# Interleave the first two FFN gate/up chunks with the norms that close the output projection

## The chip, the cores and the metric

The kernel runs on all 8 NeuronCores of one Trainium2 chip, each core on its own prompt and its own 16 decode sequences, with no communication between cores. The metric is device time in microseconds, that of the slowest core. Engines are named as the profile does: PE is TensorE (matmuls; PEld its weight loads), ACT is ScalarE, DVE is VectorE, POOL is GpSimd, SP is SyncE. Each runs its own queue of instructions in the order in which the program issued them, and waits on semaphores for the others.

## The reference, cut to what matters

Four decoder layers; in each, a mixer and a SwiGLU feed-forward network (FFN), both between two RMS norms. The change touches the seam between the two.

```python
def rms_norm(x, g):
    return x * lax.rsqrt(jnp.mean(x * x, axis=-1, keepdims=True) + EPS) * g
...
        x = x + rms_norm(merged @ w_out[l], post_mix_norm[l])     # D_MODEL = 1024
        hf = rms_norm(x, pre_ffn_norm[l])
        f = (jax.nn.silu(hf @ w_gate[l]) * (hf @ w_up[l])) @ w_down[l]   # D_FF = 2816
        x = x + rms_norm(f, post_ffn_norm[l])
```

## The kernel before

Features lie on the 128 partitions, tokens along the free dimension. The tokens are taken in two halves (`s`): the first has 1104 columns in three tiles, `tiles = [(0,80), (80,592), (592,1104)]`, called t0, t1, t2 here; the second has 1024 columns in two tiles of 512, called t0 and t1. Inside a half all four layers run one after the other, so the seam that is changed comes eight times: four times with three tiles, four times with two.

On-chip tensors: `x` is the residual stream (f32, 8 chunks of 128 features), `act` the normed input of a matrix product (bf16, 8 chunks), `F1` (F in the profile) the output of a projection (f32), `H` the FFN's hidden activations (bf16, 11 chunks), `P` the eight PSUM banks, four of which rotate over the matrix products (`mm_bank`) while bank 6 takes the sums of squares. `wsl` is a ring of 8 weight slots (`NRING`); `WS.get` returns a weight unit of 128x1024 and issues the loads of up to 5 more (`AHEAD`) from POOL's queue, each of which waits until PE has read the slot for the last time. All operations are issued through `Sched.op` in the order of the Python program; there is no reordering, so the order of the calls is the order on each engine.

`rms_apply` makes one norm of one tile: for each of 8 chunks ACT squares it (L359) and PE adds it into bank 6 with a matmul against ones (L361), then ACT takes Ln (L364) and Exp (L366) to get `rstd`, then something is applied chunk by chunk. In `postnorm_residual` (called `postf` here) DVE scales F1 into `tmpa`, two buffers (L380), and POOL adds it to x (L382). In `prenorm` (`pref`) DVE writes act (L372).

`tile_outer_phase` runs the output projection: for each tile eight groups of 8 matmuls, copied from PSUM to F1 in turn by ACT (L884) and DVE (L886), with the norms of earlier tiles between them. Its last lines are the seam:

```python
            postf(*tiles[nt - 1])
            if pref is not None:
                if nt >= 2:
                    pref(*tiles[nt - 2])
                pref(*tiles[nt - 1])
```

After it the FFN begins. For each chunk `c` of 11, and each tile, PE makes a gate group and an up group of 8 matmuls each (L345), ACT takes Silu of the gate (L904), DVE multiplies it with the up product into H (L906). Ln and Exp on one side and Silu on the other need different tables on ACT; a switch shows as ACT_TABLE_LOAD.

Of the kernel before, what the change touches and what calls it, by code (L numbers as in the profile page):

```python
# [25 lines left out]
NRING = 8  # L26
# [134 lines left out]
def build_program():  # L161
# [34 lines left out]
    with contextlib.ExitStack() as st:  # L196
# [70 lines left out]
        def pk(i):  # L267
            return ("P", i)
# [68 lines left out]
        def mm_bank():  # L337
            i = rr["mm"]
            rr["mm"] = (i + 1) % 4
            return i  # L340

        def mm_group(out_ap, out_key, terms):
            n = len(terms)
            for j, (lt, rh, rk) in enumerate(terms):
                S.op("pe", lambda e, lt=lt, rh=rh, j=j: e.matmul(out_ap, lhsT=lt, rhs=rh, start=(j == 0), stop=(j == n - 1)),  # L345
                     reads=rk, writes=[out_key], inc=(j == n - 1))

        def akeys(buf, chunks, s, lo_, hi_):
            return [(buf, c, sg) for c in chunks for sg in segs_of(s, lo_, hi_)]
# [20 lines left out]
        def prenorm(l, s, lo_, hi_, gcol):  # L370
            def app(c, rs, rk):
                S.op("dve", lambda e: e.scalar_tensor_tensor(act[:, c, lo_:hi_], x[:, c, lo_:hi_], prm[:, l, gcol + c:gcol + c + 1], rs, ALU.mult, ALU.mult),  # L372
                     reads=akeys("x", [c], s, lo_, hi_) + [rk, "prm"], writes=akeys("act", [c], s, lo_, hi_))
            rms_apply(s, lo_, hi_, x, "x", 8, 0, gcol, l, app)
# [16 lines left out]
                if i >= 1:  # L391
                    pref(*tiles[i - 1])

        def tile_outer_phase(pidxs, tiles, mm_fn, postf, pref):
            last = pidxs[-1]
            ws = [WS.get(p, ahead=min(AHEAD, last - p)) for p in pidxs]
            nt = len(tiles)
            for ti, (lo_, hi_) in enumerate(tiles):
                for half in range(2):
                    for m in range(4 * half, 4 * half + 4):  # L400
                        mm_fn(m, ws[m], lo_, hi_)
                    if half == 0 and ti >= 1:
                        postf(*tiles[ti - 1])
                    if half == 1 and ti >= 2 and pref is not None:
                        pref(*tiles[ti - 2])
            postf(*tiles[nt - 1])
            if pref is not None:
                if nt >= 2:
                    pref(*tiles[nt - 2])
                pref(*tiles[nt - 1])  # L410

        def main_passes():
          for s in range(2):
# [12 lines left out]
              for l in range(DEPTH):  # L426
# [450 lines left out]
                  def mm_out(m, wwk, lo_, hi_):  # L877
                      w, wk = wwk
                      n = hi_ - lo_
                      b = mm_bank()  # L880
                      mm_group(P[b][:, 0:n], pk(b),
                               [(w[:, kc, :], act[:, kc, lo_:hi_], [wk] + akeys("act", [kc], s, lo_, hi_)) for kc in range(8)])
                      if m % 2 == 0:
                          S.op("act", lambda e: e.copy(F1[:, m, lo_:hi_], P[b][:, 0:n]), reads=[pk(b)], writes=akeys("F1", [m], s, lo_, hi_))  # L884
                      else:
                          S.op("dve", lambda e: e.tensor_copy(F1[:, m, lo_:hi_], P[b][:, 0:n]), reads=[pk(b)], writes=akeys("F1", [m], s, lo_, hi_))  # L886
                  tile_outer_phase([plan_idx[("out", s, l, m)] for m in range(8)], tiles, mm_out,
                                   lambda lo_, hi_: postnorm_residual(l, s, lo_, hi_, 8),
                                   lambda lo_, hi_: prenorm(l, s, lo_, hi_, 16))

                  chk("A3_%d_%d" % (s, l))
                  for hf in range(2):
                      for c in range(11):
                          wg, wgk = WS.get(plan_idx[("g", s, l, hf, c)])
                          wu, wuk = WS.get(plan_idx[("u", s, l, hf, c)])
                          for (lo_, hi_) in tiles:
                              n = hi_ - lo_
                              bg_ = mm_bank(); bu_ = mm_bank()
                              mm_group(P[bg_][:, 0:n], pk(bg_),
                                       [(wg[:, kc, :], act[:, kc, lo_:hi_], [wgk] + akeys("act", [kc], s, lo_, hi_)) for kc in range(8)])  # L900
                              mm_group(P[bu_][:, 0:n], pk(bu_),
                                       [(wu[:, kc, :], act[:, kc, lo_:hi_], [wuk] + akeys("act", [kc], s, lo_, hi_)) for kc in range(8)])
                              j = rr["ev"]; rr["ev"] ^= 1
                              S.op("act", lambda e: e.activation(tmpb[j][:, 0:n], P[bg_][:, 0:n], AF.Silu), reads=[pk(bg_)], writes=[("tmpb", j)])  # L904
                              extra = [("vsb", sg) for sg in range(10)] if c in (6, 7, 8) else []
                              S.op("dve", lambda e: e.tensor_tensor(H[:, c, lo_:hi_], P[bu_][:, 0:n], tmpb[j][:, 0:n], ALU.mult),  # L906
                                   reads=[pk(bu_), ("tmpb", j)], writes=akeys("H", [c], s, lo_, hi_) + extra)
                      def mm_down(m, wwk, lo_, hi_, hf=hf):
                          w, wk = wwk
                          n = hi_ - lo_  # L910
                          b = mm_bank()
                          mm_group(P[b][:, 0:n], pk(b),
                                   [(w[:, kc, :], H[:, kc, lo_:hi_], [wk] + akeys("H", [kc], s, lo_, hi_)) for kc in range(11)])
                          fk = akeys("F1", [m], s, lo_, hi_)
                          if hf == 0:
                              S.op("act", lambda e: e.copy(F1[:, m, lo_:hi_], P[b][:, 0:n]), reads=[pk(b)], writes=fk)  # L916
                          else:
                              S.op("dve", lambda e: e.tensor_tensor(F1[:, m, lo_:hi_], P[b][:, 0:n], F1[:, m, lo_:hi_], ALU.add), reads=[pk(b)] + fk, writes=fk)
                      if hf == 0:
                          for m in range(8):  # L920
                              wwk = WS.get(plan_idx[("d", s, l, hf, m)])
                              for (lo_, hi_) in tiles:
                                  mm_down(m, wwk, lo_, hi_)
                      else:
                          tile_outer_phase([plan_idx[("d", s, l, 1, m)] for m in range(8)], tiles, mm_down,
                                           lambda lo_, hi_: postnorm_residual(l, s, lo_, hi_, 24),
                                           (lambda lo_, hi_: prenorm(l + 1, s, lo_, hi_, 0)) if l < DEPTH - 1 else None)
# [159 lines left out]
```

How the kernel before makes its waits and increments, by code:

```python
    def _need(self, eng, deps):  # L51
        e = self.engs[eng]
        kn = self.known[eng]
        for tl, v in deps.items():
            if v <= 0 or kn.get(tl, 0) >= v:
                continue
            if tl == eng:
                if eng == "pe" or eng == "sp" or v > self.cnt[eng]:
                    continue
            else:
                assert v <= self.cnt[tl], ("wait on un-issued event", eng, tl, v, self.cnt[tl])
            e.wait_ge(self.sem[tl], v)
            kn[tl] = v
# [36 lines left out]
    def op(self, eng, fn, reads=(), writes=(), inc=True):  # L100
        self._need(eng, self._collect(reads, writes, eng))
        ins = fn(self.engs[eng])
        ticket = self.cnt[eng] + 1
        if inc:
            ins.then_inc(self.sem[eng], 1)
            self.cnt[eng] = ticket
        self._record((eng, ticket), reads, writes)
        return ins
# [1 line left out]
    def dma(self, q, out, in_, reads=(), writes=()):  # L110
        pre = "w" if q == "pool" else "d"
        ch = "%s%d" % (pre, self.dma_rr[pre])
        self.dma_rr[pre] = (self.dma_rr[pre] + 1) % self.n_dma
        deps = self._collect(reads, writes)
        if self.cnt[ch] > 0:
            deps[ch] = max(deps.get(ch, 0), self.cnt[ch])
        self._need(q, deps)
        ins = self.engs[q].dma_start(out=out, in_=in_)
        self.cnt[ch] += 16
        ins.then_inc(self.sem[ch], 16)
        self._record((ch, self.cnt[ch]), reads, writes)
        return ins
```

## Time and profile before

| | us |
|---|---|
| two timed runs | 5183.47 and 4823.86, median 5003.66 |
| profiled execution, its own time | 4823.42 |
| its span, slowest core | 4822.4 (the others 4798.9 and up) |
| PE busy | 3665.1 (76%) |
| ACT busy, DVE busy, POOL busy | 1874.9, 1851.3, 1313.0 |

Times in the rows are microseconds from the start of the span. A row of the timeline gives start, duration, engine, line, operation, what it writes and reads, the count of merged instructions, and in brackets the idle time before it with what ended it. All matmuls of projections go through one helper and have one line, L345; which one is meant is told by its place in time. PEclk is TensorE's granted clock as a share of 2.4 GHz; it is either 0.50 or 1.00, and a value between is a mean over a stretch.

### The profile page before, as it was taken

Reading aid. Unit: us, or ns where it says so; the run is one execution under the profiler, and the core shown is the slowest. Engines: PE = TensorE matmul, PEld = TensorE weight load, DVE = VectorE, ACT = ScalarE, POOL = GpSimd, SP = SyncE. Lnnn points to the kernel's source line nnn. Section 1 sums busy time; section 2 is a strip of 40 time slices with the busy share of each in tenths; the row PEclk is TensorE's granted clock in tenths of the full one; section 3 lists DMA queues with packets and bytes.
Section 4 is the critical chain, followed back from the end, with each engine's and each line's share of the span. In section 5 each row is a group of like instructions: output and inputs, shape, how many; then the busy total and the mean of one; then the engine's idle time right before and its main releaser. Section 6 shows DMA issues by size and latency. Waiting matters only on the chain.

```text
span 4822.4 us, 61247 instructions; the slowest of 8 cores (4798.9 to 4822.4 us)
## 1 busy us (share of the span) xinstructions
PE 3665.1 (76%) x18520; PEld 1592.0 (33%) x18520; DVE 1851.3 (38%) x3170; ACT 1874.9 (39%) x3420; POOL 1313.0 (27%) x1687
## 2 busy tenths in 40 slices
PE   4568985579964799755896668976799668976797
PEld 1223432234422244322343223432243223422243
DVE  2544145441244431454413453136413543146413
ACT  3543236442254521454321553136412553146411
POOL 1503124221134121260312223125212423125212
PEclk8758987579976699875898768988799778987798
DMA  5223421314323054121343213522153214512153
GB/s 103 29 31 55 71 46 22 47 27 71 48 40 38 18 77 69 31 32 15 49 70 87 65 24 55 78 43 37 21 77 48 49 20 67 78 31 37 27 77 77
DMA packets 178573, 239.80 MB, mean 50 GB/s; under 512 B 76880, under 2 KB 79440, under 8 KB 178000
## 3 DMA queue, kind: packets, MB, share of 16 engines
q0 software_dynamic: 129312, 205.77, 28.6%
q1 hardware_dynamic: 48944, 30.12, 2.5%
q8 instruction: 160, 2.62, 0.2%
q14 instruction: 157, 1.29, 0.1%
HBM read 431.16 MB, written 18.51 MB: 93 GB/s over the span
## 4 chain that ended last, share of the span: by engine, by line
PE 59%; ACT 12%; DVE 10%; issue 8%; POOL 6%; DMA 4%; ACTq 0%; DVEq 0%; SPq 0%; POOLq 0%
PE P L345 51%; POOL x L382 3%; DVE tmpa L380 3%; PE P L693 3%; DVE arena L464 2%; PE P L361 2%; ACT sq L359 2%; DMA arena<-cache_v 1%; ACT arena L701 1%; DMA x<-xT_in 1%; DVE act L372 1%; PE P L655 1%; DVE arena L485 1%; ACT arena L661 1%; ACT arena L702 1%
## 5 line engine op out<-in xcount | busy, mean ns | idle before, releaser
L345 PE MATMUL P<-act,wsl 128*128 128x512 bf16 (+1 forms) x11520 | 2218.5, 357 | 103.6 <-ACT tmpb L609 32.0
L345 PEld LDWEIGHTS P<-act,wsl 128*128 128x128 bf16 x11520 | 1028.8, 103 | 1283.3 <-issue 275.3
L906 DVE TENSOR_TENSOR H<-P,tmpb 128x512 bf16<-128x512 f32 (+1 forms) x440 | 262.4, 602 | 1305.2 <-PE P L345 1137.5
L382 POOL TENSOR_TENSOR x<-x,tmpa 128x512 f32<-128x512 f32 (+1 forms) x320 | 390.7, 1239 | 1259.1 <-DVE tmpa L380 1073.4
L345 PE MATMUL P<-H,wsl 128*128 128x512 bf16 (+1 forms) x3520 | 646.3, 346 | 15.0 <-DMA wsl<-w_down_u 15.0
L904 ACT ACTIVATE tmpb<-P 128x512 f32<-128x512 f32 (+1 forms) x440 | 231.2, 526 | 1007.6 <-PE P L345 1007.5
L361 PE MATMUL P<-sq,ones 128*128 128x512 bf16 (+1 forms) x720 | 289.4, 444 | 367.9 <-ACT sq L359 349.0
L345 PEld LDWEIGHTS P<-H,wsl 128*128 128x128 bf16 x3520 | 302.9, 99 | 351.3 <-issue 25.4
L380 DVE SCALAR_TENSOR_TENSOR tmpa<-F,prm_sb,rstd 128x512 f32<-128x512 f32 (+1 forms) x320 | 287.9, 933 | 256.9 <-POOL x L382 127.3
L359 ACT ACTIVATE sq<-F 128x512 bf16<-128x512 f32 (+1 forms) x400 | 193.4, 548 | 340.9 <-PE P L361 202.3
L464 DVE SCALAR_TENSOR_TENSOR arena<-F,prm_sb,arena 128x512 f32<-128x512 f32 (+1 forms) x240 | 246.7, 1028 | 202.4 <-ACT arena L461 184.8
L477 PE MATMUL P<-arena,wl 128*128 128x512 bf16 (+1 forms) x160 | 56.8, 437 | 331.7 <-ACT arena L469 306.3
L118 POOL DMA_DIRECT2D wsl<-w_gate_u x176 | 94.4, 536 | 719.8 <-PE P L345 719.8
L361 PEld LDWEIGHTS P<-sq,ones 128*128 128x128 bf16 x720 | 69.7, 100 | 582.9 <-issue 567.6
L372 DVE SCALAR_TENSOR_TENSOR act<-x,prm_sb,rstd 128x512 bf16<-128x512 f32 (+1 forms) x320 | 217.6, 751 | 74.0 <-ACT rstd L366 73.0
L359 ACT ACTIVATE sq<-x 128x512 bf16<-128x512 f32 (+1 forms) x320 | 156.4, 546 | 164.3 <-DMA x<-xT_in 69.9
L707 DVE TENSOR_TENSOR arena<-P,arena 64x256 f32<-64x256 f32 (+1 forms) x272 | 110.9, 408 | 188.3 <-ACT arena L702 153.8
L497 POOL TENSOR_TENSOR arena<-arena 128x512 f32<-128x512 f32 (+1 forms) x80 | 86.5, 1081 | 331.3 <-DVE arena L495 201.4
L916 ACT COPY F<-P 128x80 f32<-128x80 f32 (+1 forms) x160 | 79.5, 515 | 249.8 <-PE P L345 249.8
L118 POOL DMA_DIRECT2D wsl<-w_down_u x128 | 67.6, 528 | 392.7 <-PE P L345 392.7
L118 POOL DMA_DIRECT2D wsl<-w_up_u x176 | 94.3, 536 | 281.3 <-PE P L345 271.1
L487 ACT ACT_TABLE_LOAD x80 | 102.6, 1283 | 145.3 <-DVE arena L485 145.3
(134 smaller groups left out, 3267.4 us busy)
## 6 DMA issues: line engine op xcount, KB each, us to landing
wsl<-w_gate_u POOLq DMA_DIRECT2D x176, 256.0 KB, 3.8
wsl<-w_up_u POOLq DMA_DIRECT2D x176, 256.0 KB, 4.7
wsl<-w_down_u POOLq DMA_DIRECT2D x128, 352.0 KB, 5.2
wsl<-w_in_u POOLq DMA_DIRECT2D x168, 256.0 KB, 4.6
wsl<-w_out_u POOLq DMA_DIRECT2D x64, 256.0 KB, 4.5
x<-xT_in SPq DMA_DIRECT2D x32, 256.0 KB, 12.9
yT<-x SPq DMA_DIRECT2D x16, 512.0 KB, 2.7
sk_old<-cache_k SPq DMA_DIRECT2D x4, 992.0 KB, 8.3
```

The source lines that it names most:

```text
L118: ins = self.engs[q].dma_start(out=out, in_=in_)
L345: S.op("pe", lambda e, lt=lt, rh=rh, j=j: e.matmul(out_ap, lhsT=lt, rhs=rh, start=(j == 0), stop=(j == n - 1)), reads=rk, writes=[out_key] ...
L359: S.op("act", lambda e, c=c, sqt=sqt: e.activation(sqt[:, 0:n], src[:, ch0 + c, lo_:hi_], AF.Square), reads=akeys(src_name, [ch0 + c], s, ...
L361: S.op("pe", lambda e, c=c, sqt=sqt: e.matmul(P[bank][:, 0:n], lhsT=ones[:], rhs=sqt[:, 0:n], start=(c == 0), stop=(c == nch - 1)), reads= ...
L372: S.op("dve", lambda e: e.scalar_tensor_tensor(act[:, c, lo_:hi_], x[:, c, lo_:hi_], prm[:, l, gcol + c:gcol + c + 1], rs, ALU.mult, ALU.m ...
L380: S.op("dve", lambda e: e.scalar_tensor_tensor(tmpa[j][:, 0:n], F1[:, c, lo_:hi_], prm[:, l, gcol + c:gcol + c + 1], rs, ALU.mult, ALU.mul ...
L382: S.op("pool", lambda e: e.tensor_tensor(x[:, c, lo_:hi_], x[:, c, lo_:hi_], tmpa[j][:, 0:n], ALU.add), reads=akeys("x", [c], s, lo_, hi_) ...
L464: S.op("dve", lambda e, j=j: e.scalar_tensor_tensor(uu[:, p0:n], F1[:, XB0 + c, xl - 3 + j:xl - 3 + j + npr], cw(j), uu[:, p0:n], ALU.mult ...
L693: S.op("pe", lambda e, lt=lt, outp=outp, kb=kb, nk=nk, last=last: e.matmul(outp, lhsT=lt, rhs=pt[0:nk, :, kb, :, 0:nq], start=(kb == 0), s ...
L707: S.op("dve", lambda e, ps=ps, half=half: e.tensor_tensor(dst_oT[ps, 2 * g:2 * g + 2, 0:nq], pvv[ps, half, :, 0:nq], dvv[ps, half, :, 0:nq ...
L904: S.op("act", lambda e: e.activation(tmpb[j][:, 0:n], P[bg_][:, 0:n], AF.Silu), reads=[pk(bg_)], writes=[("tmpb", j)])
L906: S.op("dve", lambda e: e.tensor_tensor(H[:, c, lo_:hi_], P[bu_][:, 0:n], tmpb[j][:, 0:n], ALU.mult), reads=[pk(bu_), ("tmpb", j)], writes ...
```

## The change

The body of the FFN loop becomes a function, `ffn_chunk(hf, c, lo, hi)`, for one chunk and one tile. A new argument `pro` of `tile_outer_phase`, given only at the output projection, is called with a tile as soon as that tile's `pref` has been issued; it runs chunks 0 and 1 of the first FFN half for that tile. With three tiles, `pro(t0)` now stands ahead of the last tile's `postf`; `pro(t1)` stands between `pref(t1)` and `pref(t2)`. With two tiles, `pro(t0)` stands between `pref(t0)` and `pref(t1)`. The FFN loop then skips these two chunks. Prefetch in `pro` is limited so that all 8 ring slots hold the weights of chunks 0 to 3.

```diff
-            postf(*tiles[nt - 1])
-            if pref is not None:
+            if pro is None or pref is None:
+                postf(*tiles[nt - 1])
+                if pref is not None:
+                    if nt >= 2:
+                        pref(*tiles[nt - 2])
+                    pref(*tiles[nt - 1])
+            else:
+                for t in range(max(nt - 2, 0)):
+                    pro(*tiles[t])
+                postf(*tiles[nt - 1])
                 if nt >= 2:
                     pref(*tiles[nt - 2])
+                    pro(*tiles[nt - 2])
                 pref(*tiles[nt - 1])
+                pro(*tiles[nt - 1])
...
+                  NPRO = 2
...
+                  def ffn_chunk(hf, c, lo_, hi_):
+                      if (hf, c) not in ffn_w:
+                          gi, ui_ = plan_idx[("g", s, l, hf, c)], plan_idx[("u", s, l, hf, c)]
+                          if hf == 0 and c < NPRO:
+                              lim = plan_idx[("g", s, l, 0, 0)] + NRING - 1
+                              ffn_w[(hf, c)] = (WS.get(gi, ahead=min(AHEAD, lim - gi)), WS.get(ui_, ahead=min(AHEAD, lim - ui_)))
+                          else:
+                              ffn_w[(hf, c)] = (WS.get(gi), WS.get(ui_))
...
+                  def ffn_pro(lo_, hi_):
+                      for c in range(NPRO):
+                          ffn_chunk(0, c, lo_, hi_)
...
-                                   lambda lo_, hi_: prenorm(l, s, lo_, hi_, 16))
+                                   lambda lo_, hi_: prenorm(l, s, lo_, hi_, 16), pro=ffn_pro)
...
+                          if hf == 0 and c < NPRO:
+                              continue
```

No matmul, activation or load is added to the program or taken out; they change places. Lines below the seam move down by 10 (L884 is L894) and the Silu and product lines by 12 (L904 is L916, L906 is L918).

ACT's queue at the seam of a layer in the first half, before: squares of F (postf of t2), of x (pref of t1) and of x (pref of t2), each with its Ln and Exp, then the FFN's Silus.

```order
L359 ACTIVATE sq<-F 128x512 x8
L364 ACTIVATE rstd<-P,epsc 128x512
L366 ACTIVATE rstd<-rstd 128x512
L359 ACTIVATE sq<-x 128x512 x8
L364 ACTIVATE rstd<-P,epsc 128x512
L366 ACTIVATE rstd<-rstd 128x512
L359 ACTIVATE sq<-x 128x512 x8
L364 ACTIVATE rstd<-P,epsc 128x512
L366 ACTIVATE rstd<-rstd 128x512
L904 ACTIVATE tmpb<-P 128x80
```

The same place in the changed kernel:

```order
L916 ACTIVATE tmpb<-P 128x80 x2
L359 ACTIVATE sq<-F 128x512 x8
L364 ACTIVATE rstd<-P,epsc 128x512
L366 ACTIVATE rstd<-rstd 128x512
L359 ACTIVATE sq<-x 128x512 x8
L364 ACTIVATE rstd<-P,epsc 128x512
L366 ACTIVATE rstd<-rstd 128x512
L916 ACTIVATE tmpb<-P 128x512 x2
L359 ACTIVATE sq<-x 128x512 x8
L364 ACTIVATE rstd<-P,epsc 128x512
L366 ACTIVATE rstd<-rstd 128x512
L916 ACTIVATE tmpb<-P 128x512 x2
```

Two Silus now stand ahead of the squares of F for t2, and two more ahead of the squares of x for t2.

PE's queue at the same place, before: the last output projection groups, all the sums of squares, then the FFN chunk by chunk.

```order
L345 MATMUL P<-act,wsl 128x512 x32
L361 MATMUL P<-sq,ones 128x80 x8
L361 MATMUL P<-sq,ones 128x512 x24
L345 MATMUL P<-act,wsl 128x80 x16
L345 MATMUL P<-act,wsl 128x512 x32
```

and in the changed kernel:

```order
L345 MATMUL P<-act,wsl 128x512 x32
L361 MATMUL P<-sq,ones 128x80 x8
L345 MATMUL P<-act,wsl 128x80 x32
L361 MATMUL P<-sq,ones 128x512 x16
L345 MATMUL P<-act,wsl 128x512 x32
L361 MATMUL P<-sq,ones 128x512 x8
L345 MATMUL P<-act,wsl 128x512 x32
```

The four groups of t0 and of t1 now stand between the sums of squares. On POOL, in the first half, the loads of the first 8 gate/up units stand behind the additions of t2 (x16 are those of t1 and t2) before:

```order
L382 TENSOR_TENSOR x<-x,tmpa 128x80 x8
L382 TENSOR_TENSOR x<-x,tmpa 128x512 x16
L118 DMA wsl<-w_gate_u 128x1024
L118 DMA wsl<-w_up_u 128x1024
L118 DMA wsl<-w_gate_u 128x1024
```

and in the changed kernel:

```order
L382 TENSOR_TENSOR x<-x,tmpa 128x80 x8
L382 TENSOR_TENSOR x<-x,tmpa 128x512 x8
L118 DMA wsl<-w_gate_u 128x1024
L118 DMA wsl<-w_up_u 128x1024
L118 DMA wsl<-w_gate_u 128x1024
```

There the eight loads come after the additions of t1 alone; the 8 additions of t2 follow the eighth load.

ACT's queue at the seam of the last layer of the second half, from the last output copies on, before:

```order
L884 COPY F<-P 128x512 x2
L359 ACTIVATE sq<-F 128x512 x8
L364 ACTIVATE rstd<-P,epsc 128x512
L366 ACTIVATE rstd<-rstd 128x512
L359 ACTIVATE sq<-x 128x512 x8
L364 ACTIVATE rstd<-P,epsc 128x512
L366 ACTIVATE rstd<-rstd 128x512
L359 ACTIVATE sq<-x 128x512 x8
```

and in the changed kernel:

```order
L894 COPY F<-P 128x512 x2
L359 ACTIVATE sq<-F 128x512 x8
L364 ACTIVATE rstd<-P,epsc 128x512
L366 ACTIVATE rstd<-rstd 128x512
L359 ACTIVATE sq<-x 128x512 x8
L364 ACTIVATE rstd<-P,epsc 128x512
L366 ACTIVATE rstd<-rstd 128x512
L916 ACTIVATE tmpb<-P 128x512 x2
L359 ACTIVATE sq<-x 128x512 x8
```

With two tiles nothing moves ahead of `postf`; the two Silus of t0 move ahead of the squares of x for t1.

## Rows read from the trace of the kernel before

**Rows 1.** The page: PE's busy time, and the chain that ended last by engine.

```profile
PE 3665.1 (76%) x18520; PEld 1592.0 (33%) x18520; DVE 1851.3 (38%) x3170; ACT 1874.9 (39%) x3420; POOL 1313.0 (27%) x1687
...
PE 59%; ACT 12%; DVE 10%; issue 8%; POOL 6%; DMA 4%; ACTq 0%; DVEq 0%; SPq 0%; POOLq 0%
```

**Rows 2.** Busy time by stretch, three seams: last output copy to chunk 1's last product.

```profile
core 3: us, PE busy (x) PEld busy (x) DVE busy (x) ACT busy (x) POOL busy (x), PEclk, DMA share, GB/s
386.20:430.40 44.20, 29.34 (x134) 11.45 (x135) 26.89 (x40) 18.38 (x33) 19.18 (x21) 0.65 0.43 61
1038.10:1079.60 41.50, 28.62 (x133) 11.29 (x134) 26.90 (x39) 18.19 (x33) 19.17 (x21) 0.67 0.40 66
...
2925.60:2965.40 39.80, 27.64 (x88) 9.40 (x89) 23.79 (x28) 17.62 (x30) 19.17 (x21) 0.65 0.40 67
```

**Rows 3.** The same view, two seams: last output copy to the FFN's first matmul.

```profile
386.20:410.70 24.50, 10.33 (x19) 2.01 (x20) 19.80 (x28) 13.99 (x25) 17.27 (x17) 0.50 0.15 21
...
2925.60:2948.10 22.50, 10.34 (x20) 2.04 (x20) 15.11 (x16) 13.95 (x25) 16.93 (x17) 0.50 0.13 19
```

**Rows 4.** Timeline of DVE at the first seam (first half, layer 0).

```profile
386.13 2.81 DVE L372 SCALAR_TENSOR_TENSOR act<-x,prm_sb,rstd 128x80 bf16<-128x80 f32 x8
389.96 1.42 DVE L380 SCALAR_TENSOR_TENSOR tmpa<-F,prm_sb,rstd 128x512 f32<-128x512 f32 x2 [1.02 <-ACT rstd L366]
...
401.98 12.69 DVE L372 SCALAR_TENSOR_TENSOR act<-x,prm_sb,rstd 128x512 bf16<-128x512 f32 x16
```

**Rows 5.** Timeline of DVE, chunk 1's last product there (x2 with the next one).

```profile
429.72 0.90 DVE L906 TENSOR_TENSOR H<-P,tmpb 128x512 bf16<-128x512 f32 x2 [2.76 <-PE P L345]
```

**Rows 6.** Timeline of POOL at the first seam.

```profile
384.49 2.86 POOL L382 TENSOR_TENSOR x<-x,tmpa 128x512 f32<-128x512 f32 x2 [0.70 <-DVE tmpa L380]
...
404.79 0.57 POOL L118 DMA_DIRECT2D wsl<-w_gate_u  x1
```

**Rows 7.** Timeline of PE at the first seam, the FFN's first two groups.

```profile
410.70 1.12 PE L345 MATMUL P<-act,wsl 128*128 128x80 bf16 x8 [4.29 <-DVE act L372]
412.51 21.70 PE L345 MATMUL P<-act,wsl 128*128 128x80 bf16 x123 [0.70 <-DMA wsl<-w_up_u]
```

**Rows 8.** Timeline of ACT at the first seam: the norm's steps, then the first Silu.

```profile
388.31 0.69 ACT L364 ACTIVATE rstd<-P,epsc 128x512 f32<-128x512 f32 x1 [0.83 <-PE P L361]
389.09 0.63 ACT L366 ACTIVATE rstd<-rstd 128x512 f32<-128x512 f32 x1
389.62 4.25 ACT L359 ACTIVATE sq<-x 128x512 bf16<-128x512 f32 x8
...
411.90 1.28 ACT L904 ACT_TABLE_LOAD   x1 [3.93 <-PE P L345]
...
416.72 0.60 ACT L904 ACTIVATE tmpb<-P 128x512 f32<-128x512 f32 x1 [3.29 <-PE P L345]
```

**Rows 9.** Timeline of ACT earlier in that layer: Ln after another table.

```profile
219.41 1.28 ACT L364 ACT_TABLE_LOAD   x1 [3.36 <-PE P L361]
220.71 0.33 ACT L364 ACTIVATE rstd<-P,epsc 128x80 f32<-128x80 f32 x1
```

**Rows 10.** Timeline of DVE, POOL and PE at the fifth seam (second half, layer 0).

```profile
2941.32 12.69 DVE L372 SCALAR_TENSOR_TENSOR act<-x,prm_sb,rstd 128x512 bf16<-128x512 f32 x16
2944.14 0.58 POOL L118 DMA_DIRECT2D wsl<-w_gate_u  x1
...
2948.08 37.17 PE L345 MATMUL P<-act,wsl 128*128 128x512 bf16 x160 [2.33 <-DVE act L372]
...
2964.71 0.69 DVE L906 TENSOR_TENSOR H<-P,tmpb 128x512 bf16<-128x512 f32 x1 [2.76 <-PE P L345]
```

**Rows 11.** Stretches at the start of the FFN: PE busy, matmuls, granted clock.

```profile
412.60:417.00 4.40, 4.40 (x18) 1.87 (x18) 2.22 (x5) 1.10 (x3) 0.00 (x0) 0.50 1.07 137
...
2948.10:2953.10 5.00, 5.00 (x12) 0.50 1.12 203
2955.00:2965.00 10.00, 10.00 (x48) 1.00 0.54 83
```

More of the change, by code:

```diff
@@ L392, in norm_pair, with tile_outer_phase @@
                     pref(*tiles[i - 1])
-        def tile_outer_phase(pidxs, tiles, mm_fn, postf, pref):
+        def tile_outer_phase(pidxs, tiles, mm_fn, postf, pref, pro=None):
             last = pidxs[-1]
@@ L886, in mm_out @@
                           S.op("dve", lambda e: e.tensor_copy(F1[:, m, lo_:hi_], P[b][:, 0:n]), reads=[pk(b)], writes=akeys("F1", [m], s, lo_, hi_))
+                  ffn_w = {}
+                  NPRO = 2
[7 more added lines that the diff above has]
+                              ffn_w[(hf, c)] = (WS.get(gi), WS.get(ui_))
+                      (wg, wgk), (wu, wuk) = ffn_w[(hf, c)]
+                      n = hi_ - lo_
+                      bg_ = mm_bank(); bu_ = mm_bank()
+                      mm_group(P[bg_][:, 0:n], pk(bg_),
+                               [(wg[:, kc, :], act[:, kc, lo_:hi_], [wgk] + akeys("act", [kc], s, lo_, hi_)) for kc in range(8)])
+                      mm_group(P[bu_][:, 0:n], pk(bu_),
+                               [(wu[:, kc, :], act[:, kc, lo_:hi_], [wuk] + akeys("act", [kc], s, lo_, hi_)) for kc in range(8)])
+                      j = rr["ev"]; rr["ev"] ^= 1
+                      S.op("act", lambda e: e.activation(tmpb[j][:, 0:n], P[bg_][:, 0:n], AF.Silu), reads=[pk(bg_)], writes=[("tmpb", j)])
+                      extra = [("vsb", sg) for sg in range(10)] if c in (6, 7, 8) else []
+                      S.op("dve", lambda e: e.tensor_tensor(H[:, c, lo_:hi_], P[bu_][:, 0:n], tmpb[j][:, 0:n], ALU.mult),
+                           reads=[pk(bu_), ("tmpb", j)], writes=akeys("H", [c], s, lo_, hi_) + extra)
+                  def ffn_pro(lo_, hi_):
+                      for c in range(NPRO):
+                          ffn_chunk(0, c, lo_, hi_)
                   tile_outer_phase([plan_idx[("out", s, l, m)] for m in range(8)], tiles, mm_out,
                                    lambda lo_, hi_: postnorm_residual(l, s, lo_, hi_, 8),
-                                   lambda lo_, hi_: prenorm(l, s, lo_, hi_, 16))
+                                   lambda lo_, hi_: prenorm(l, s, lo_, hi_, 16), pro=ffn_pro)
                   chk("A3_%d_%d" % (s, l))
@@ L893, in main_passes @@
                       for c in range(11):
-                          wg, wgk = WS.get(plan_idx[("g", s, l, hf, c)])
-                          wu, wuk = WS.get(plan_idx[("u", s, l, hf, c)])
+                          if hf == 0 and c < NPRO:
+                              continue
                           for (lo_, hi_) in tiles:
[L897 to L907, printed above, removed]
+                              ffn_chunk(hf, c, lo_, hi_)
                       def mm_down(m, wwk, lo_, hi_, hf=hf):
```

## The prediction, made before the changed kernel ran

> **What bounds the kernel now.** I read the page first: PE is busy for 76% of the span and holds 59% of the chain that ended last, and no other engine holds over 12% of it [rows 1]. So the time is PE's work plus PE's idle gaps, and the seam between output projection and FFN is one such gap, eight times. The view by stretches gives its size. From the last output copy to the last product of FFN chunk 1 it takes 44.2 us in the first seam, 41.5 in the second and 39.8 in the fifth [rows 2]; the third and fourth (41.2) and the last three (39.6 to 40.3) are like these. In the part before the first FFN matmul, 24.5 and 22.5 us, PE is busy for 10 us, with nothing but sums of squares, and the granted clock is 0.50, that is 1.2 GHz [rows 3]. That idle time is what the change reaches for.
>
> What holds PE there is a chain over three engines: squares on ACT, sums on PE, Ln and Exp on ACT [rows 8], 8 scalings on DVE in step with 8 additions on POOL, from 389.96 to 402, then 16 writes of act on DVE, 0.79 us each (12.69 / 16) [rows 4]. The weights sit at its end: the first load leaves POOL at 404.79, only behind the additions [rows 6], and the first matmul starts 5.9 us later. Its row blames act, but act of t0 was complete at 386.13 + 2.81 = 388.94 [rows 4, 7]: the load was late.
>
> **The sum's base.** The profiled execution took 4823.42 us, in line with the lower timed run, 4823.86. The sum is made against it and not against the median of the two runs, 5003.66. A measurement of this kernel can tell about 2% from no change, which is 96 us, or 12 us per seam.
>
> **What the change does on each queue.** The matmuls, activations and loads are the same ones. PE, ACT, DVE and POOL each take the moved instructions in their new place, so whatever stands behind a moved instruction waits for it. The instructions that matter are the Silus. A Silu waits for a gate group on PE, which waits for act of its tile. Behind the Silus on ACT now stand the squares of the next norm. Before, ACT ran the squares of t2 while DVE was still scaling. Now the norm of the last tile can't begin until the previous tile's gate product is complete. What was parallel becomes serial.
>
> *First half, the part ahead of postf of t2.* POOL ends the additions of t1 at 384.49 + 2.86 = 387.35 [rows 6] and issues the eight loads there. With the delays of before, the first gate group starts 5.9 us later, at 393.3, and further loads come 1.8 us apart (410.70 to 412.51) [rows 7], so gate 1 starts at 396.9 and, with 1.1 us for 8 matmuls of 80 columns, ends at 398.0. Hand-over and Silu take 0.5 (an estimate, under the 0.60 of a 512-column Silu [rows 8]), so the squares of F start at 398.5 and end 4.25 later, at 402.8. The last sum comes back 0.83 after that. Ln now needs another table than Silu: 1.30, from the load's start to the activation's [rows 9]. From Ln's start to the first scaling it was 389.96 - 388.31 = 1.65 [rows 4, 8]. That gives 406.6 in place of 389.96: the scalings of t2 start **16.6 us later**. The additions, the squares of x for t1 and the writes of act for t1 keep their lengths behind it. The loads themselves cost nothing on POOL, which has no addition to make until 406.6. They are also no longer last at the end of the seam.
>
> *First half, from act of t1 on.* Before, act of t1 is complete at 401.98 + 6.35 = 408.3, and chunk 1 of all tiles is done at 430.4 (429.72 + 0.69) [rows 4, 5, 10]: 22.1 us. Now, from act of t1: the last matmul of gate 0, 0.45; up 0 and gate 1, 16 matmuls. These are 0.42 us each at 1.2 GHz (12 in 5.00) and 0.21 at 2.4 GHz (48 in 10.00) [rows 11]. The clock rose 4.5 and 5.0 us after PE had begun to work without a break (412.51 to 417.0, 2948.1 to 2953.1) [rows 7, 10, 11], and it will have fallen in the gap, as it is at 0.50 throughout rows 3. So 4.7 us at the slow rate for 11 matmuls, 5 more at the fast one: 5.7. Then hand-over and Silu 0.8; the squares of x for t2 4.25; sum, table, Ln, Exp and hand-over 0.83 + 1.30 + 1.65 = 3.8; eight writes of act 6.35, with gate 0 of t2 following them chunk by chunk and ending 0.45 later; 24 matmuls from a low clock again, 7.4; the last product 0.9. Together 30.1, **8.0 us more** than 22.1. Silu's own table loads lie beside the groups that follow it on PE and cost nothing, which would end if those groups took less than 1.3 + 0.6.
>
> So 24.6 us per seam in the first half.
>
> *Second half.* Nothing moves ahead of postf, and the loads stand where they stood. The first group starts at 2948.1 as before; twelve matmuls by 2953.1 at the low rate, twelve more by 2955.6 [rows 10, 11]; Silu 0.8; squares 4.25; 3.8; act 6.35; 0.45 + 7.4 + 0.9: chunk 1 is done at 2979.5, in place of 2964.71 + 0.69 = 2965.4 [rows 10]. **14.1 us more** per seam.
>
> Sum: 4 x 24.6 + 4 x 14.1 = 155 us, so 4823 + 155 = **4978 us**, 3.2% slower. From chunk 2 on nothing changes: eight units have landed by then, and the FFN runs at PE's pace as before.
>
> *Bounds.* The clock: if it stayed at 2.4 GHz, 16 matmuls take 3.4 and 24 take 5.0, which with the quicker follow-up takes 5.0 off a first-half seam and 2.5 off the others: 4948. If it never rose within these pieces, 6.7 and 10.1: 5004. I take the middle course because both rows of a start from rest show a rise after 4.5 to 5.0 us. The weights: in the first half they can't help before act of t0 is there (388.94), so the quickest gives 388.9 in place of 393.3 and 1.1 per group in place of 1.8, 5.8 us less per seam: 4955. I keep 5.9 since it is this seam's own row; in the second half the first matmul came after 3.9 [rows 10]. Fast clock and early weights together give 4925.
>
> The table switch: the load took 1.28 us and the Ln behind it started 0.02 later [rows 9], and twelve such loads come to stand on the path (two per seam in the first half, one in the second); they are in the sum. The Trainium skill (ScalarE: Activation LUTs, What ACT_TABLE_LOAD costs) puts a switch at about 2.66 us, the load and a drain of 1.38; by that the sum would be an estimated 12 x 1.38 = 17 us higher, 4995. No drain shows in the row, so the sum goes without it. The same page's rule, to group activations by table set, speaks against this change.
>
> **The rivals.**
>
> *The seam is filled as meant.* PE makes the groups of an earlier tile while DVE and POOL finish the last one, and nothing behind waits. For it: PE is idle for over half of rows 3, and act of t1 is complete 6.35 us ahead of act of t2. Then only the last tile's 24 matmuls follow its act: 414.7 + 0.45 + 7.4 + 0.9 = 423.5 in place of 430.4, and 2954.0 + 8.8 = 2962.8 in place of 2965.4; 4 x 6.9 + 4 x 2.6 = 38 us less, **4785**. That is not slower, though within 2%. It would need the last tile's squares to leave ACT ahead of the earlier tile's Silus; from the point where a Silu ends later than those squares could have begun, each microsecond goes onto the path. ACT's order puts the Silus first. Chance 0.05.
>
> *The first part of the delay is hidden.* If loads and t0's groups were done by the time that the copies of t2 let the squares end (387.5), the 16.6 would vanish and the rest remain: 4978 - 66 = **4912**, 1.8% slower. Against it: act of t0 alone ends at 388.94. Chance 0.05.
>
> *The clock stays up.* The groups between the sums keep PE busier, so that it runs at 2.4 GHz through the seam: **4948**. The Trainium skill (TensorE: Matmul & The Clock Gate, Why this matters for your kernels) advises against idle gaps between bursts of matmuls, since the clock falls in them, and by that rule this change would help itself. Against it: the granted clock was 0.50 all through rows 3, in which PE made one sum of squares after another (4.25 / 8 = 0.53 us each [rows 8]), and gate 0 behind the writes of act will be no denser, at one matmul in 0.79. Chance 0.13.
>
> *It stays low or the switch is dearer.* **5004**, by the way of the bounds. Chance 0.09.
>
> **How the numbers follow.** The forecast itself 0.65, and 0.03 for what I have not thought of. The likeliest is 4978. The range is 4930 to 5020: it takes in the clock's two cases and nearly both ends of the bounds, and leaves out the two cases of a hidden delay. Slower by over 2% (over 4920): 0.65 + 0.13 + 0.09 = 0.87, and 0.01 of the rest, 0.88. Within 2%: the two hidden cases, 0.10. Faster by over 2%: 0.02; no case here gives it.
>
> **What the new profile would show.** Right: in the first half the first gate group of t0 right behind the output projection, near 393, the squares of F for t2 only behind a Silu, and scalings of t2 near 406; in every seam a stretch of some 15 us between up 1 of the last tile but one and gate 0 of the last, in which PE has only sums; table loads before Ln at twelve more places on the path and before Silu more often; from chunk 2 on the same pace as before. Wrong, if the squares of the last tile start before the Silus of the earlier one have run, if the gap between the two tiles' groups is below 6 us, or if something else behind the seam (the loads for chunk 4 and on) starts to wait.

## The result

| | before | changed |
|---|---|---|
| median of all runs | 5042.92 us (10 runs) | 5009.31 us (11 runs) |
| lowest run | 4823.86 | 4964.92 |
| profiled execution | 4823.42 | 4963.58 |
| ratio, changed to before | | 1.0304, 95% interval 1.0262 to 1.0347 |

The change makes the kernel 3.0% slower. Some executions of both kernels ran with a lower clock on one die and are left out of the comparison; the two medians contain them, which is why they lie the other way round.

The page of the changed kernel, its busy times and its chain by engine, answers to [rows 1].

```profile
PE 3703.2 (75%) x18520; PEld 1598.6 (32%) x18520; DVE 1851.2 (37%) x3170; ACT 1905.5 (38%) x3444; POOL 1313.6 (26%) x1687
...
PE 57%; ACT 12%; DVE 10%; issue 9%; POOL 6%; DMA 4%; ACTq 0%; SPq 0%; DVEq 0%; POOLq 0%
```

PE has the same 18520 matmuls; ACT has 24 instructions more, all of them table loads. Shares of the whole say little more, so the seams have to be looked at. The view by stretches, from the last output copy to chunk 1's last product, for the first, second and fifth seam, answers to [rows 2].

```profile
core 1: us, PE busy (x) PEld busy (x) DVE busy (x) ACT busy (x) POOL busy (x), PEclk, DMA share, GB/s
384.50:451.30 66.80, 36.97 (x139) 12.73 (x140) 27.16 (x40) 25.96 (x42) 19.29 (x21) 0.67 0.28 40
1057.10:1120.40 63.30, 36.95 (x139) 12.69 (x140) 27.16 (x40) 25.96 (x42) 19.28 (x21) 0.68 0.26 42
...
3012.60:3064.90 52.30, 30.33 (x88) 9.71 (x89) 23.87 (x28) 19.79 (x32) 19.19 (x21) 0.64 0.31 51
```

They were 44.2, 41.5 and 39.8 us long. The eight seams together last 465.6 us where they lasted 327.8, so 138 of the 140 us by which the profiled executions differ are here. Over the eight cores the sum was 323 to 329 before and 462 to 468 now. What follows in the FFN, from chunk 1 to the last product of H of each layer, takes 1467.4 us in sum in both kernels.

PE's timeline at the first seam (compare [rows 7]):

```profile
391.15 1.12 PE L345 MATMUL P<-act,wsl 128*128 128x80 bf16 x8 [13.38 <-DMA wsl<-w_gate_u]
...
397.14 0.69 PE L345 MATMUL P<-act,wsl 128*128 128x80 bf16 x8 [0.96 <-DMA wsl<-w_up_u]
...
420.00 11.85 PE L345 MATMUL P<-act,wsl 128*128 128x512 bf16 x31 [1.08 <-DVE act L372]
431.69 3.86 PE L361 MATMUL P<-sq,ones 128*128 128x512 bf16 x8
439.34 7.83 PE L345 MATMUL P<-act,wsl 128*128 128x512 bf16 x17 [3.79 <-DVE act L372]
```

The first FFN group starts at 391.15 instead of 410.70, 20 us sooner, and yet the seam ends later: between the groups of t0 (to 397.8) and of t1 there are 20 us, and between those of t1 (to 431.85) and of t2 another 7.5. ACT's timeline at the same place (compare [rows 8]) shows what fills them.

```profile
396.28 0.24 ACT L916 ACTIVATE tmpb<-P 128x80 f32<-128x80 f32 x1 [2.40 <-PE P L345]
396.41 4.26 ACT L359 ACTIVATE sq<-F 128x512 bf16<-128x512 f32 x8
401.48 1.28 ACT L364 ACT_TABLE_LOAD   x1 [0.81 <-PE P L361]
402.78 0.69 ACT L364 ACTIVATE rstd<-P,epsc 128x512 f32<-128x512 f32 x1
...
430.28 0.60 ACT L916 ACTIVATE tmpb<-P 128x512 f32<-128x512 f32 x1 [3.69 <-PE P L345]
430.77 4.26 ACT L359 ACTIVATE sq<-x 128x512 bf16<-128x512 f32 x8
435.63 1.28 ACT L364 ACT_TABLE_LOAD   x1 [0.60 <-PE P L361]
```

Twice the squares begin only behind a Silu, and Ln behind a table load. But on PE, too, the sums of squares start only where the groups end (431.69, groups to 431.85): the rows alone do not tell which of the two queues binds. DVE's timeline, answering to [rows 4], carries it on: scalings of t2 from 404.43 instead of 389.96.

```profile
404.43 1.41 DVE L380 SCALAR_TENSOR_TENSOR tmpa<-F,prm_sb,rstd 128x512 f32<-128x512 f32 x2 [6.18 <-ACT rstd L366]
...
416.44 7.39 DVE L372 SCALAR_TENSOR_TENSOR act<-x,prm_sb,rstd 128x512 bf16<-128x512 f32 x8
...
438.44 5.39 DVE L372 SCALAR_TENSOR_TENSOR act<-x,prm_sb,rstd 128x512 bf16<-128x512 f32 x8 [5.72 <-ACT rstd L366]
```

The sixteen writes of act that stood together before, 12.69 us, have come apart, with 14.6 us between the two eights. The fifth seam, PE, ACT and DVE (compare [rows 10]):

```profile
3035.23 9.37 PE L345 MATMUL P<-act,wsl 128*128 128x512 bf16 x32 [14.23 <-DVE act L372]
3044.43 3.81 PE L361 MATMUL P<-sq,ones 128*128 128x512 bf16 x8
3052.02 6.50 PE L345 MATMUL P<-act,wsl 128*128 128x512 bf16 x11 [3.79 <-DVE act L372]
...
3043.45 4.26 ACT L359 ACTIVATE sq<-x 128x512 bf16<-128x512 f32 x8
3048.32 1.28 ACT L364 ACT_TABLE_LOAD   x1 [0.60 <-PE P L361]
...
3051.12 5.39 DVE L372 SCALAR_TENSOR_TENSOR act<-x,prm_sb,rstd 128x512 bf16<-128x512 f32 x8 [5.66 <-ACT rstd L366]
```

The same pattern once: groups of t0, then squares, sums, table, act, then groups of t1, nothing beside anything.

The granted clock, in stretches at the first seam (compare [rows 11]): in the groups behind the writes of act of t1 (which end at 423.83), then beside and behind the writes of act of t2 (which end at 443.83).

```profile
425.00:428.00 3.00, 3.00 (x8) 1.06 (x7) 0.00 (x0) 1.58 (x2) 0.00 (x0) 0.50 0.01 3
429.00:430.50 1.50, 1.50 (x9) 0.68 (x7) 0.00 (x0) 0.22 (x1) 0.00 (x0) 1.00 0.00 0
440.00:444.00 4.00, 3.53 (x7) 0.65 (x8) 3.83 (x6) 0.00 (x0) 0.00 (x0) 0.50 0.00 0
446.00:450.00 4.00, 4.00 (x20) 1.79 (x19) 0.69 (x1) 1.19 (x2) 1.06 (x2) 1.00 0.78 109
```

In the groups of t1 it is 0.50 (1.2 GHz) up to 428.00 and 1.00 (2.4 GHz) from 429.00; in those of t2 it is 0.50 up to 444.00 and 1.00 from 446.00.

### The profile page after: what moved, and what is told of

Same layout as the page of the kernel before. It is cut to its first block, busy times and chain, and to the rows that moved or that the text cites. A ratio compares the mean times of both kernels' runs of the same rounds, so it can differ in the third digit from the quotient of the medians.

```text
span 4962.5 us, 61195 instructions; the slowest of 8 cores (4938.4 to 4962.5 us)
## 1 busy us (share of the span) xinstructions
PE 3703.2 (75%) x18520; PEld 1598.6 (32%) x18520; DVE 1851.2 (37%) x3170; ACT 1905.5 (38%) x3444; POOL 1313.6 (26%) x1687
## 4 chain that ended last, share of the span: by engine, by line
PE 57%; ACT 12%; DVE 10%; issue 9%; POOL 6%; DMA 4%; ACTq 0%; SPq 0%; DVEq 0%; POOLq 0%
PE P L345 49%; POOL x L382 3%; PE P L703 3%; DVE tmpa L380 3%; PE P L361 2%; DVE arena L474 2%; ACT sq L359 2%; DVE act L372 1%; DMA arena<-cache_v 1%; ACT arena L711 1%; DMA x<-xT_in 1%; POOL arena L507 1%; DVE arena L495 1%; PE P L665 1%; ACT rstd L364 1%
## 5 line engine op out<-in xcount | busy, mean ns | idle before, releaser
L345 PE MATMUL P<-act,wsl 128*128 128x512 bf16 (+1 forms) x11520 | 2265.6, 360 | 272.6 <-DVE act L372 143.4
L918 DVE TENSOR_TENSOR H<-P,tmpb 128x512 bf16<-128x512 f32 (+1 forms) x440 | 262.5, 602 | 1374.9 <-PE P L345 1167.3
L916 ACT ACTIVATE tmpb<-P 128x512 f32<-128x512 f32 (+1 forms) x440 | 231.6, 526 | 977.8 <-PE P L345 977.6
L361 PE MATMUL P<-sq,ones 128*128 128x512 bf16 (+1 forms) x720 | 278.0, 429 | 302.3 <-ACT sq L359 279.0
## 6 DMA issues: line engine op xcount, KB each, us to landing
x<-xT_in SPq DMA_DIRECT2D x32, 256.0 KB, 12.8
```

The source lines that it names most:

```text
L361: S.op("pe", lambda e, c=c, sqt=sqt: e.matmul(P[bank][:, 0:n], lhsT=ones[:], rhs=sqt[:, 0:n], start=(c == 0), stop=(c == nch - 1)), reads= ...
```

## The experiments

Theory S says that the loss is serial order: the last tile's norm stands behind the earlier tile's groups and Silus. The rivals: T, the table switches; L, the way in which the weights are taken and when they land; and, inside S, which queue it is, ACT (A) or PE (P). Each run is told by its lowest time, with 4823 for before and 4964 for the changed kernel; the sum over the eight seams is from the view by stretches, cut as above. Outside the seams and the FFN behind them the eight cores of the kernel before differ by 20 us among themselves (4474 to 4495); differences of 10 us and less are therefore read from the seams and not from the times.

**All norms first.** In `tile_outer_phase` of the changed kernel:

```diff
-                for t in range(max(nt - 2, 0)):
-                    pro(*tiles[t])
                 postf(*tiles[nt - 1])
                 if nt >= 2:
                     pref(*tiles[nt - 2])
-                    pro(*tiles[nt - 2])
                 pref(*tiles[nt - 1])
-                pro(*tiles[nt - 1])
+                for t in range(nt):
+                    pro(*tiles[t])
```

> All norms of the seam are issued ahead of all early FFN groups; chunks 0 and 1 still run tile by tile. Theory S (the loss is serial order: the last tile's norm stands behind the earlier tile's groups and Silus): the order on ACT, PE and DVE is that of before up to the first FFN group, so the time of before comes back, 4823 us within 10, against 4964 of the changed kernel. Rival L (the loss is in how the weights are taken: the prefetch that is cut at 8 units, or chunks 0 and 1 taken tile by tile): the weights are taken here just as in the changed kernel, so most of the 140 us stays, 4900 or more. A third theory, T (table switches on ACT), also expects the time of before, since one switch per seam is left, and is told apart by the run with Identity.

Measured 4846, 13 us above the expected range: of the 140 us 118 are gone, so L falls as the main cause. The first and fifth seam of core 3 by stretches:

```profile
382.60:426.30 43.70, 29.79 (x134) 11.84 (x135) 26.86 (x40) 18.41 (x33) 19.22 (x21) 0.65 0.41 60
...
2928.80:2968.50 39.70, 27.57 (x88) 9.44 (x89) 23.78 (x28) 17.63 (x30) 19.21 (x21) 0.66 0.40 65
```

The second half is as before. In the first half a seam takes 43.4 to 43.7 on this core, 2 us more than the 41.2 to 41.5 that most had; the sum of the eight seams is 333 to 341 over the cores against 323 to 329. That is some 11 of the 23 us by which the expected 4823 was missed. The rest isn't in the seams; it is no larger than what the cores differ by outside them, and its cause stays open.

**Only t0 ahead.** `pro(t0)` stays ahead of `postf`, the other calls of `pro` behind all norms.

> Only the groups of t0 stay ahead of the last tile's postf (first half alone); the rest stands behind all norms, so the second half is as in the run with all norms first. Theory S: the first part of the delay stays whole, 13.7 us per first-half seam in the mean of the changed kernel's trace (16.1, 12.9, 12.8, 13.1), less some 4 us for groups of t0 that are already made when the FFN starts: 4823 + 4 x 10 = 4863 us (4850 to 4880). Rival: the two parts of the delay aren't additive, and one alone is hidden by the chain of scalings and additions: 4835 or less.

Measured 4866. By stretches, first and fifth seam (of an execution of 4871):

```profile
386.00:437.70 51.70, 31.17 (x138) 12.15 (x139) 26.89 (x39) 23.81 (x40) 19.24 (x21) 0.67 0.32 50
...
2966.00:3006.10 40.10, 27.36 (x88) 9.36 (x89) 23.77 (x29) 17.66 (x30) 19.19 (x21) 0.66 0.41 66
```

The first-half seams are 50.2 to 51.7, 9 us over before where 10 were expected; the second half is as before. So the first part of the delay is there without the second.

**t0 behind.** The counterpart: `pro(t0)` moves behind `pref(t1)`, to stand with `pro(t1)` ahead of the last `pref`.

```diff
-                for t in range(max(nt - 2, 0)):
-                    pro(*tiles[t])
                 postf(*tiles[nt - 1])
                 if nt >= 2:
                     pref(*tiles[nt - 2])
-                    pro(*tiles[nt - 2])
+                    for t in range(nt - 1):
+                        pro(*tiles[t])
```

> The groups of t0 are moved behind the last postf, to stand with those of t1 ahead of the last prenorm; the loads then stand behind the additions again. Theory S, step by step: in a first-half seam the scalings of t2 start as early as before, but the four loads land some 9 us after their issue (4 units at 1.3 to 1.8 us), so the groups of t0 end and those of t1 start about 6 us later than act of t1 is there; then the serial path of the second part: some 15 us per seam more than before, and 12.5 in the second half: 4823 + 4 x 15 + 4 x 12.5 = 4933 us (4920 to 4945). Rival (the first part, 55 us, goes and nothing takes its place): 4909 or less.

Measured 4942. By stretches, and PE's timeline at the first seam:

```profile
382.10:442.00 59.90, 32.45 (x132) 12.34 (x135) 27.16 (x40) 20.51 (x35) 19.26 (x21) 0.65 0.33 44
...
2991.10:3043.20 52.10, 28.29 (x86) 9.37 (x89) 23.83 (x28) 19.76 (x32) 19.15 (x21) 0.65 0.35 51
...
405.79 1.12 PE L345 MATMUL P<-act,wsl 128*128 128x80 bf16 x8 [15.47 <-DMA wsl<-w_gate_u]
...
411.92 1.54 PE L345 MATMUL P<-act,wsl 128*128 128x80 bf16 x10 [0.56 <-DMA wsl<-w_up_u]
```

Only 22 us of the first part's 55 go. On this core the first-half seams are 58.9 to 59.9, 17 us over before; over the eight cores it is 16 in the mean, where 15 were expected. The parts don't add up, because loads, landing late again, take the place of the delay that is removed: act of t1 is complete at 405.28, but the groups of t0 wait for their weights until 411.92, and those of t1 stand behind them.

**Identity for Silu.** `AF.Silu` becomes `AF.Identity` in chunks 0 and 1 of the first FFN half, which leaves the Silu out there.

> The changed kernel with Identity in place of Silu in chunks 0 and 1 of the first FFN half (the output is then another one); Identity needs no other table, so the order stays and the table switches inside the seam go. Theory S: twelve switches come off the path, 1.3 us each by the rows: 4964 - 16 = 4948 us. By the price in the Trainium skill (ScalarE: Activation LUTs, What ACT_TABLE_LOAD costs), 2.66 each, it would be an estimated 4932. Rival T (switches are the main cost of the change): the time falls by most of the 140 us, to 4870 or less.

Measured 4947. The count of table loads at Ln, the changed kernel:

```profile
L364 ACT ACT_TABLE_LOAD  x28: 1283/1283/1283, 217.8 to 4923.6; - x28
```

and with Identity, as many as the kernel before has:

```profile
L364 ACT ACT_TABLE_LOAD  x16: 1283/1283/1283, 218.2 to 4906.7; - x16
```

Twelve loads fewer and 17 us less, 1.4 us for each (the twelve loads at Silu that go with them lay beside PE's groups). Theory T falls. So does the price of 2.66 us a switch that the Trainium skill gives (ScalarE: Activation LUTs, What ACT_TABLE_LOAD costs), for switches whose engine was idle before, as here.

**Silus behind the next norm.** PE's order is left alone; on ACT and DVE the Silu and product of an early tile are issued after the next norm. (The part of the edit that makes `ffn_chunk` hand them back as calls is not shown.)

```diff
+                late = []
                 for t in range(max(nt - 2, 0)):
-                    pro(*tiles[t])
+                    late += pro(*tiles[t])        # matmuls now, Silu and product later
                 postf(*tiles[nt - 1])
                 if nt >= 2:
                     pref(*tiles[nt - 2])
-                    pro(*tiles[nt - 2])
+                    for ev in late:
+                        ev()
+                    late = pro(*tiles[nt - 2])
                 pref(*tiles[nt - 1])
-                pro(*tiles[nt - 1])
+                for ev in late:
+                    ev()
+                for ev in pro(*tiles[nt - 1]):
+                    ev()
```

> The order of PE is that of the changed kernel, but the Silus and products of an early tile are issued behind the next norm, so that on ACT no square stands behind a Silu. Theory A (ACT's queue is what binds, as the prediction put it: the Silus are the instructions that matter): the squares start as early as before, and most of the loss goes: 4840 to 4870 us. Theory P (PE's own order binds as much: the sums of squares stand behind the early groups on PE, and four square buffers are all that ACT can run ahead): the sums still start when the groups end, 1.2 to 2 us per seam are won: 4964 - 14 = 4950 us (4935 to 4960).

Measured 4949. PE, ACT and DVE at the first seam:

```profile
397.41 3.65 PE L361 MATMUL P<-sq,ones 128*128 128x512 bf16 x8
...
379.23 2.17 ACT L359 ACTIVATE sq<-F 128x512 bf16<-128x512 f32 x4
398.14 2.19 ACT L359 ACTIVATE sq<-F 128x512 bf16<-128x512 f32 x4 [16.74 <-PE P L361]
401.15 0.69 ACT L364 ACTIVATE rstd<-P,epsc 128x512 f32<-128x512 f32 x1 [0.83 <-PE P L361]
...
402.81 1.41 DVE L380 SCALAR_TENSOR_TENSOR tmpa<-F,prm_sb,rstd 128x512 f32<-128x512 f32 x2 [14.76 <-ACT rstd L366]
```

Four squares run at once, at 379.23, 17 us sooner than in the changed kernel. Then ACT stands for 16.74 us: its four buffers are full until PE sums them, and the sums are queued behind the groups of t0 on PE, which wait for weights. The scalings of t2 start at 402.81 where the changed kernel had 404.43. Theory A falls. Against the run with all norms first (4846), in which the Silus are late as well, the order of PE is worth about 100 us, what its early groups wait for weights included.

**Both.** Identity and the late place together (the Silu is left out as above).

> The fourth corner of a square: changed kernel 4964, Identity alone 4947, Silus behind the next norm alone 4949, and here both (the output is another one, as with Identity alone). Theory P (on ACT only the table switches cost; where the Silus stand costs nothing, since the sums wait on PE's own order): both edits take away the same twelve switches, so together no more than one: 4945 us within 6. Theory A' (the place on ACT has a price of its own beside the switches): the gains add up, 4964 - 17 - 15 = 4932 or less.

Measured 4944, with a ratio to before of 1.0253 (1.0219 to 1.0286). The seams sum to 465.6 in the changed kernel, 448.9 with Identity, 447.0 with late Silus, 442.9 with both. If the gains were independent it would be 430; if they were the same one, 447. So more than half of the 18.6 us that the late place gave was table switches (its loads at Ln are 20, eight fewer than 28, some 10 us at 1.3 each), and the place on ACT as such has a price of some 6 us in all eight seams.

**Early loads in the changed kernel.** Four gate/up units are loaded as soon as the last tile's first four output groups are issued.

```diff
                         mm_fn(m, ws[m], lo_, hi_)
+                    if half == 0 and ti == nt - 1 and pro is not None:
+                        WS.get(last + 1, ahead=3)
                     if half == 0 and ti >= 1:
```

> The changed kernel with the first four gate/up units loaded as soon as the last tile's first four output groups have read their slots, so that they are there long before t0's act. Theory S with the loads as a term of the first part: in a first-half seam the groups of t0 start with act of t0 and aren't spaced by landings, 5.8 us less in the first seam and about 3 in the other three; nothing in the second half, where act of t0 comes last: 4964 - 15 = 4949 us. Rival (the loads aren't last there): 4964 within 5.

Measured 4934: 30 us less, twice what was expected. A second run gave rows:

> The changed kernel with four early loads once more, for its rows: its quickest run took 4934, 15 us less than theory S expected. Theory S (loads as a term of the first part alone): the scalings of t2 start some 10 us later than before in every first-half seam, and the second half's seams are those of the changed kernel, 52.3 to 52.8 us. Rival (the loads also hold something else, in the second half or behind the seam): a second-half seam is shorter by 1 us or more, or the stretch behind it is.

Measured 4937. PE's and DVE's timeline at the first seam, then PE's at the fifth, and the fifth by stretches:

```profile
384.57 3.37 PE L345 MATMUL P<-act,wsl 128*128 128x80 bf16 x32 [8.17 <-DVE act L372]
...
395.92 1.41 DVE L380 SCALAR_TENSOR_TENSOR tmpa<-F,prm_sb,rstd 128x512 f32<-128x512 f32 x2 [7.50 <-ACT rstd L366]
...
3008.63 0.59 PE L345 MATMUL P<-act,wsl 128*128 128x512 bf16 x1 [9.24 <-DVE act L372]
3010.30 11.59 PE L345 MATMUL P<-act,wsl 128*128 128x512 bf16 x31 [1.08 <-DVE act L372]
...
2991.00:3041.10 50.10, 31.58 (x88) 9.40 (x89) 23.83 (x28) 19.76 (x32) 17.02 (x17) 0.66 0.20 31
```

In the first half the scalings of t2 now start 12.7 us after the last output copy (at 383.2), 9.0 later than before, near the 10 that S expected. But the second-half seams fell too, from 52.4 to 50.2: the rival holds. The expectation had it that act of t0 comes last there. It does, but chunk by chunk: with weights at hand gate 0 follows the writes of act from 3008.63 on and is nearly done when the last one is, whereas in the changed kernel it began behind the load, at 3035.23, when the last of the eight was being written. So landing weights cost the changed kernel 28 us in all, about 19 in the first half and 9 in the second.

**Early loads alone.** The same hook in the kernel before, with nothing else changed.

> The kernel before with the same four early loads and no other change. Read from its rows, the FFN's first matmul waits for its load in the first half (4 us after the last sum in the first seam, 2 in the others, and 0.7 for the second unit), hardly in the second half (0.4): 5 + 3 x 3 + 4 x 0.4 = 16 us less, 4808 us, 0.3%. Rival (the clock, still low at that point, or act of the last tile takes the time back): 4823 within 4.

Measured 4810, ratio 0.9959 (0.9942 to 0.9977): 0.4% faster than the kernel before, a small gain that is clear of the noise. It is 14 us by the lowest times, 17 in the seams and 20 by the ratio. POOL and PE at the first seam, PE at the fifth, and two stretches:

```profile
361.61 0.57 POOL L118 DMA_DIRECT2D wsl<-w_gate_u  x1 [4.13 <-PE P L345]
...
404.89 7.66 PE L345 MATMUL P<-act,wsl 128*128 128x80 bf16 x37
...
2931.46 6.34 PE L345 MATMUL P<-act,wsl 128*128 128x512 bf16 x20
...
384.90:424.00 39.10, 28.56 (x132) 11.28 (x135) 26.85 (x40) 18.38 (x33) 17.12 (x17) 0.69 0.33 42
...
2911.50:2950.00 38.50, 26.94 (x86) 8.98 (x89) 23.71 (x28) 17.62 (x30) 17.09 (x17) 0.70 0.28 44
```

The first load leaves POOL at 361.61 instead of 404.79, ahead of the additions, and the FFN's groups start right behind the last sum of squares. The seams sum to 310.6 where they had 327.8.

**Both: all norms first and early loads.**

> All norms first and the four early loads. In the run with all norms first a seam took 1 to 3 us longer than before, which theory L' puts down to four units that are now wanted within the short groups of t0, where two were wanted before: with early loads that goes and the seam is that of before with early loads: 4810 us within 8. Rival (taking chunks 0 and 1 tile by tile costs in another way): 4825 or more.

The lowest run was 4814, ratio 0.9981 (0.9967 to 0.9995), within the expected range; but the seams did not become those of early loads alone, as the expectation had it. By stretches, second and fifth seam:

```profile
core 0: us, PE busy (x) PEld busy (x) DVE busy (x) ACT busy (x) POOL busy (x), PEclk, DMA share, GB/s
1035.80:1077.60 41.80, 28.98 (x132) 11.78 (x135) 26.75 (x38) 18.03 (x33) 17.01 (x17) 0.67 0.23 37
2923.30:2960.20 36.90, 26.48 (x86) 9.11 (x89) 23.66 (x28) 17.63 (x30) 17.01 (x17) 0.67 0.27 41
```

With weights at hand the second-half seams are the shortest of all, 37 us, and most of those of the first half 42, 3 us longer than with early loads alone; a few are longer still, up to 45. Taking chunks 0 and 1 tile by tile helps with two tiles and harms with three; why it harms there was not tried. The seams sum to 318 on this core, against 437.1 in the changed kernel with the same early loads: where no load holds anything up, the order still costs 119 us, of which table switches (some 17) and the Silus' place (some 6) are the small part.

## Why the prediction was right or wrong

Two steps failed: the sum's base, which decided how the stated time reads, and "the instructions that matter are the Silus", which named the wrong queue. The serial order itself, and most terms of the sum, were right.

*The sum's base.* The prediction said that the sum "is made against it and not against the median of the two runs, 5003.66". The sum was right as a difference: 155 us or 3.2% against 4823, measured 140 us or 3.0%. But a time of 4978 stands below the median that was shown and so, beside that median, reads as a gain of 0.5%, where the kernel became 3.0% slower. The runs showed how far a median is from the base: 5042.92 against 4823 for the same kernel. What the trace gives is a ratio to its own execution, and the time had to be stated on the base on which it would be read.

*"The instructions that matter are the Silus"* fell. The squares do stand behind the Silus, as the rows show, but moving the Silus away gave 15 us and taking their table away 17, largely the same microseconds. What binds is PE's own order, about 100 us: the sums of squares stand behind the early groups, and ACT gets no further ahead of them than its four buffers of squares. The sum came near all the same because Silu and sums wait for the same groups, so that the path is almost as long by either queue.

*First part, 16.6 us.* Right in kind. The first seam had 16.1; the other three had 12.8 to 13.1, since weights landed sooner there. The 5.9 us of the first seam was its own row and not that of the others: the term was mis-sized by 11 us in sum.

*Second part, 8.0 us, and second half, 14.1 us.* Measured 6.4 to 8.9 and 12.1 to 12.8. The clock was at 0.50 in the first of the groups and at 1.00 later, as assumed. Too long was the term for the last tile's writes of act, 6.35: they took 5.39, eight times 1.0. Too long was also the low clock behind these writes in the first seam, where it was at 1.00 from 446.00 and the sum had 4.7 us of matmuls at the low rate from 443.8. Against that, act of t1 was complete at 409.4 before and not at 408.3, as the first eight of the sixteen writes took 7.4 us and not half of 12.69. That these errors offset each other in the first half, so that 8.0 lies within what was measured, is luck.

*The new profile.* The first group came at 391.15 and the scalings at 404.43, near the 393 and 406 that were named (the whole seam began 1.7 us sooner). The "stretch of some 15 us" between up 1 and gate 0 of the last tile did not come: it is 7.5 us at the first seam and 7.4 at the fifth, and the sum's own terms give some 8.

*Table switches.* Twelve more at Ln, as counted, at 1.3 to 1.4 us each.

*Bounds on the weights.* "In the first half they can't help before act of t0 is there" held; but with no load in the way a second-half seam is 2.2 us shorter, and the bounds had no term for that.

*The rivals.* The seam filled as meant, 4785, did not come: every seam grew. The first part hidden, 4912, did not come either. The clock staying up, 4948, is refuted by the stretches at 0.50. The advice against idle gaps (the Trainium skill, TensorE: Matmul & The Clock Gate, Why this matters for your kernels) had nothing to hold on to here, since the moved matmuls only moved the gap.

Why was there nothing to gain by filling the gap? There was little to fill it with. Before, PE's sums of t2 were done at 406.4 and act of t1 at 409.4: until then only the groups of t0 could run, and those waited for weights. Moving loads alone recovers that, 14 to 20 us.

## What to carry to other kernels

Filling an idle engine with work from behind a wait only helps if nothing that feeds the wait is queued behind that work; with in-order queues, list for every engine what comes to stand behind the moved instructions, the sums and squares of the next step first. Before moving compute, look at what the first instruction behind the gap really waits for: here it was a load stuck behind the additions of the engine that issues it, and four lines to issue it earlier gained 14 us where the reordering lost 140. A profile gives differences and ratios; state a forecast on the base on which it will be measured.

## What the runs showed of the hardware that was not expected

DVE's writes of act depend on what POOL does. Eight of them took 7.39 us where the first ones ran beside POOL's additions (from 416.44, additions to 419.31) and 5.39 where POOL was idle (from 438.44), 0.67 each. In the first eight two writes took 1.75 each, and they are the two that began before the additions ended; the other six took 0.74, and all eight of the second group 0.75. The 12.69 for sixteen in [rows 4] is the two together, 7.4 and 5.3.
